# A router, the entry to 32 experts, and row sums of squares, rearranged in a two-network kernel

**Trace summary.** The page is one execution under the profiler, slowest core; times in us unless marked ns, Lnnn a source line. Parts: engine busy times, 40 slices in busy tenths (PEclk is TensorE's granted clock), DMA queues, the critical chain, the costliest instruction groups (busy, mean ns, idle before and its releaser), DMA issues. The chain is left out here.

```text
span 2755.9 us, 36442 instructions
## 1 busy us (share of the span) xinstructions
PE 2460.0 (89%) x15176; PEld 1632.7 (59%) x15176; DVE 762.0 (28%) x1853; ACT 553.6 (20%) x1374; POOL 38.8 (1%) x50
## 2 busy tenths in 40 slices
PE   6999978997978887979887767999999999999998
PEld 4785746686433333423332225877887788678887
DVE  1010345432111110111111003642440325624431
ACT  2110112411111111211111013441110211512110
POOL 0000001000000000000000000100000000100000
PEclk9999999998999998999899888999999999999999
DMA  7132242144699999899999994323333333123432
GB/s 313 63 135 77 95 155 89 60 172 170 255 421 420 407 420 421 326 420 420 421 420 421 421 421 174 121 75 109 139 133 125 134 142 138 46 77 122 153 121 78
DMA packets 86934, 608.35 MB, mean 221 GB/s; under 512 B 9552, under 2 KB 11728, under 8 KB 16080
## 3 DMA queue, kind: packets, MB, share of 16 engines
q1 hardware_dynamic: 86224, 602.49, 55.3%
q0 software_dynamic: 400, 2.46, 0.2%
q10 hardware_dynamic: 144, 1.05, 0.1%
HBM read 604.91 MB, written 1.05 MB: 220 GB/s over the span
## 5 line engine op out<-in xcount | busy, mean ns | idle before, releaser
L500 PE MATMUL bank<-arena,ring 128*128 128x272 f32 (+3 forms) x3200 | 761.7, 400 | 8.2 <-ACT arena L839 4.1
L500 PEld LDWEIGHTS bank<-arena,ring 128*128 128x128 f32 x3200 | 609.7, 191 | 154.1 <-issue 54.5
L2208 PE MATMUL bank<-arena 128*32 128x512 f32 x2184 | 281.0, 632 | 53.2 <-DMA arena<-in_w_e 53.2
L530 PE MATMUL bank<-arena,ring 128*128 128x272 f32 (+2 forms) x1216 | 281.2, 391 | 6.0 <-DVE arena L1666 6.0
L530 PEld LDWEIGHTS bank<-arena,ring 128*128 128x128 f32 x1216 | 233.9, 193 | 49.2 <-DVE arena L1666 6.9
L1542 DVE TENSOR_TENSOR arena<-bank,arena 128x256 f32<-128x256 f32 x56 | 23.8, 424 | 825.3 <-PE bank L2187 825.3
L2208 PE MATMUL bank<-ring,arena 128*32 128x512 f32 x1400 | 180.1, 624 | 49.6 <-DMA ring<-in_w_e 49.3
L2208 PEld LDWEIGHTS bank<-arena 128*32 128x32 f32 x2184 | 60.8, 112 | 214.5 <-DMA arena<-in_w_e 110.8
L1652 DVE SCALAR_TENSOR_TENSOR arena<-arena,par 128x272 f32<-128x272 f32 (+1 forms) x296 | 148.8, 503 | 10.5
L2225 PE MATMUL bank<-arena 128*32 128x256 f32 x1824 | 121.6, 411 | 28.7 <-DMA arena<-in_w_e 26.5
L990 ACT ACTIVATE arena<-bank 32x256 f32<-32x256 f32 x224 | 83.9, 374 | 252.2 <-PE bank L2225 249.8
(11 more groups left out here) (394 smaller groups left out, 2209.0 us busy)
## 6 DMA issues: line engine op xcount, KB each, us to landing
arena<-in_w_e SPq DMA_DIRECT2D x222, 1024.0 KB, 25.9
ring<-in_w_e SPq DMA_DIRECT2D x162, 1024.0 KB, 25.9
ring<-in_w_up SPq DMA_DIRECT2D x44, 1024.0 KB, 4.8
ring<-in_w_l SPq DMA_DIRECT2D x37, 1024.0 KB, 4.8
ring<-in_w_ada SPq DMA_DIRECT2D x24, 1024.0 KB, 6.3
ring<-in_w_proj SPq DMA_DIRECT2D x24, 1024.0 KB, 4.8
ring<-in_w_down SPq DMA_DIRECT2D x32, 704.0 KB, 4.0
ring<-in_w_merge SPq DMA_DIRECT2D x16, 1024.0 KB, 4.7
```

The costliest lines, as they stand in the source:

```text
L500: mm = pe.matmul(o[:, a:n], ring[:, s, k * 256 + c * P:k * 256 + (c + 1) * P], rhs(k), start=(k == 0), stop=(k == KT - 1))
L530: mm = pe.matmul(o[:, a:n], ring[:, s, k * P:(k + 1) * P], rhs(part * kt + k), start=(part == 0 and k == 0), stop=(part == parts - 1 and k ...
L2208: mm = pe.matmul(bank[q * GROUP:(q + 1) * GROUP, 4 + g % 2, :], xe[:, (g // CHUNK) % 2, k, s:s + GROUP], w[:, q * 512:(q + 1) * 512], star ...
```

**Starting point.**

- time, median of 3 runs: 2755.63 us (2755.54 to 2761.25)
- profiled execution, its own time: 2757.8 us
- its span: 2755.9 us
- TensorE products busy: 2460.0 us (89%)
- VectorE busy: 762.0 us (28%)
- ScalarE busy: 553.6 us (20%)
- GpSimd busy: 38.8 us (1%)
- read from memory: 604.91 MB

**Computes.**

```python
def diff_attend(q, k, v, lam):                      # 8 heads, m = 2 maps of width 64
    s = jnp.einsum('bhmqd,bhmkd->bhmqk', q, k) * DH_D ** -0.5
    p = jax.nn.softmax(s, axis=-1)
    a = p[:, :, 0] - lam * p[:, :, 1]
    return jnp.einsum('bhqk,bhkd->bhqd', a, v)

# moe_ffn, in short
logits = xf @ router_w + router_b
top_val, top_idx = lax.top_k(logits, 4)
gate = jax.nn.softmax(top_val, axis=-1)
hcat = xf[tok] @ w1[e] + b1[e]
act = h_glu * jax.nn.sigmoid(1.702 * h_glu) * (h_lin + 1)
y = sum over the four of gate * (act @ w2[e] + b2[e])

# second_block, in short, twice
h = h + rms_norm(mixer(rms_norm(h, pre), *mix), post)
h = h + rms_norm(conv_ffn(rms_norm(h, f_pre), w_up, c_w, c_b, w_down), f_post)
```

**Change tried.** In the attention, each head's scores are products over the 64 partitions of one map, in place of 128 partitions with half of the queries set to zero; the zeroed copies go, and the two maps of a query tile lie side by side. Ahead of the router, squares and their sums are taken tile by tile behind the projection. The router's logits come before the transposes of its input, the products that turn the two biases are moved into items 1 and 2, and three of the first four gathers into item 0. Barriers 5 to 8 are replaced by semaphores of the single steps, and by a barrier that only the branch has. The last gates are turned during the last item, and the last scatter is reported in four steps. In the second network GpSimd adds the squares of tiles 0 to 6 of each of the four results, and TensorE multiplies ones with that sum and with tile 7. A one-element Sqrt is put ahead of those squares.

```diff
+            act.wait_ge(sem("merged"), 1)
+            for k in range(KT):
+                tile_taken(act, at, k % 2 == 1)
+                act.activation(sq2[:, k, :], xT[:, k, :], ACT.Square).then_inc(sem("squares"), 1)
...
             def result_tiles(parts, g, a=0):
 
+                sqrt_table()
...
-            phase(dve, 8)
             for k in range(KT):
+                dve.wait_ge(sem("scattered"), k // 2 + 1)
...
-            for m in range(2):
-                pool.memset(qz[m][64 * (1 - m):64 * (2 - m), :, :], 0.0)
-                pool.tensor_copy(qz[m][64 * m:64 * m + 64, :, :], qd[64 * m:64 * m + 64, :, :])
...
+            def add_squares(step, done, a=0):
+
+                for k in range(1, KT - 1):
+                    pool.wait_ge(sem("squares"), done + k + 1)
+                    pool.tensor_tensor(sqb[:, 0, a:], sqb[:, 0, a:], sqb[:, k, a:], ALU.add).then_inc(sem("square_part"), 1)
+                    pool.wait_ge(sem("square_part"), (KT - 2) * step + k)
+                pool.nop().then_inc(sem("square_sum"), 1)
...
             def d_scores(h):
-                for j in range(4):
-                    m, qt = j // 2, j % 2
+                for qt in range(2):
                     if h >= 1:
-                        pe.wait_ge(sem("probs"), 4 * h + j - 3)
-                    pe.matmul(bank[:, j, :], qz[m][:, h, qt * P:(qt + 1) * P], kd[:, h, :],
-                              start=True, stop=True).then_inc(sem("scores"), 1)
+                        pe.wait_ge(sem("probs"), 4 * h + 2 * qt - 2)
+                    for m in range(2):
+                        pe.matmul(bank[:, 2 * qt + m, :], qd[64 * m:64 * m + 64, h, qt * P:(qt + 1) * P],
+                                  kd[64 * m:64 * m + 64, h, :], start=True, stop=True).then_inc(sem("scores"), 1)
...
-            project(pe, at, 4, lambda k: y1[:, k, :], T)
-            phase(pe, 5)
-
-            norm_sums(pe, at, lambda k: sq2[:, k, :], T)
-            pe.wait_ge(sem("u2_ready"), KT)
+            def x_sum(k):
+                pe.wait_ge(sem("squares"), at.norm + k + 1)
+                mm = pe.matmul(bank[:, NB_NORM, 0:T], ones, sq2[:, k, :], start=(k == 0), stop=(k == KT - 1))
...
+            project(pe, at, 4, lambda k: y1[:, k, :], T, behind=lambda c: x_sum(c - 1) if c >= 1 else None)
+            x_sum(KT - 1)
+            at.norm += KT
+            for k in range(KT):
+                pe.wait_ge(sem("u2_ready"), k + 1)
+                for t in range(TT):
+                    mm = pe.matmul(bank[:, 4, t * NE:(t + 1) * NE], u2T[:, k, t * P:(t + 1) * P], wr[:, k, :],
+                                   start=(k == 0 and t == 0), stop=(k == KT - 1), skip_group_check=True)
...
-            for k in range(2 * KT):
-                mm = pe.matmul(bank[:, 4, k * NE:(k + 1) * NE], b1r[0:NE, k * P:(k + 1) * P], perm[0:NE, 0:NE],
-                               start=True, stop=True)
-            mm.then_inc(sem("b1_turned"), 1)
...
-            for o in range(KT):
-                pe.matmul(bank[:, o // 2, (o % 2) * T:(o % 2 + 1) * T], b2r[0:NE, o * P:(o + 1) * P], pgT[0:NE, :],
-                          start=(o % 2 == 0), stop=True, skip_group_check=True)
-            phase(pe, 6)
...
             pe.wait_ge(sem("sel_ready"), 1)
-            for b in range(4):
-                gather(0, b, 6 + b % 2)
+            pe.wait_ge(sem("most_known"), 1)
+            gather(0, 0, 6)
...
                 for k in range(KT):
+                    if n == 0 and k % 2 == 0 and k < 6:
+                        gather(0, k // 2 + 1, 7 if k % 4 == 0 else 6)
                     if n < NI:
                         w1_step(n, k)
+                    if n == 1 and k < 4:
+                        turn_b1(k)
+                    if n == 2:
+                        add_b2(k)
...
-            phase(pe, 7)
-            most = pe.value_load(most_i[0:1, 0:1], min_val=0, max_val=T)
             with pe.If(most > 0):
+                more_barrier(pe, 1)
...
             def result_sum(out):
 
-                if out >= 1:
-                    row_sum(out - 1)
                 if out == KT - 1:
-                    row_sum(out)
+                    a = at.a
+                    at.post += 1
+                    pe.wait_ge(sem("square_sum"), at.post)
+                    pe.matmul(bank[:, NB_NORM, a:L], ones, sqb[:, 0, a:], start=True, stop=False)
+                    pe.wait_ge(sem("squares"), at.norm + KT)
+                    pe.matmul(bank[:, NB_NORM, a:L], ones, sqb[:, KT - 1, a:], start=False, stop=True)\
+                      .then_inc(sem("norm_sum"), 1)
+                    at.norm += KT
```

More of the change, by code:

```diff
@@ L310 @@
 LATE, LAST = META - 2, META
-LAST_PHASE = 9
+LAST_PHASE = 5
 DECAYS = 6
@@ L573, in phase, with more_barrier @@
             eng.wait_ge(sem("phase"), 4 * n)
+        def more_barrier(eng, n):
+            eng.drain().then_inc(sem("more_phase"), 1)
+            eng.wait_ge(sem("more_phase"), 3 * n)
         def gate_bank(n):
@@ L632, in program @@
         sq8 = take(KT, T, at=work + 2048)
-        qz = [arena[:, a:a + NH_D * T].rearrange("p (a b) -> p a b", a=NH_D)
-              for a in (vm_at - 4 * 2 * T, vm_at + KT * T)]
         gb = og
@@ L644, in program @@
         sq2 = take(KT, T, at=2048)
-        b1r = take(2 * FF, at=4096)
-        b2r = take(D, at=6144)
+        b1r = take(2 * FF, at=2048)
+        b2r = take(D, at=24576)
         ht = take(2, 512, at=4096)
@@ L944, in _, with sqrt_table @@
                 tile_skip(at, n % 2 == 1)
[L945 to L949, removed]
+            def sqrt_table():
+                act.activation(lamc[:, 6:7], cst("eps"), ACT.Sqrt)
+            sqrt_table()
[3 more added lines that the diff above has]
+                act.activation(sq2[:, k, :], xT[:, k, :], ACT.Square).then_inc(sem("squares"), 1)
             norm_root(act, at, rs2, T, D)
@@ L980, in gates_turned @@
                     act.wait_ge(sem("quad_added"), q - 1)
-                act.activation(sgT[:, q % 2, :], bank[:, 7, 0:T], ACT.Copy).then_inc(sem("sgT_ready"), 1)
+                act.activation(sgT[:, q % 2, :], bank[:, 6 if q == QUADS - 1 else 7, 0:T], ACT.Copy)\
+                   .then_inc(sem("sgT_ready"), 1)
             def results(n):
@@ L987, in results @@
                         act.wait_ge(sem("quad_added"), g // QUAD - 1)
+                    elif g // QUAD == 1:
+                        act.wait_ge(sem("ys_cleared"), 2)
                     j = g % QUAD
@@ L1011, in _ @@
                 quad, chunk = quad_due(n), chunk_due(n)
+                if n == 1:
+                    act.wait_ge(sem("bias_step"), 1)
+                    act.activation(b1P[:, :, :], bank[:, 7, :].rearrange("p (a b) -> p a b", a=2 * KT), ACT.Copy)\
+                       .then_inc(sem("pgT_ready"), 1)
+                if n == 2:
+                    act.wait_ge(sem("most_known"), 1)
+                    most = act.value_load(most_i[0:1, 0:1], min_val=0, max_val=T)
                 if 2 <= n:
@@ L1015, in _ @@
                     sigmoid(before[0])
-                if quad is not None:
+                if quad is not None and quad < QUADS - 1:
                     gates_turned(quad)
@@ L1027, in _ @@
                     gathered(chunk, 3, 7)
-            phase(act, 7)
-            most = act.value_load(most_i[0:1, 0:1], min_val=0, max_val=T)
+                if n == NI:
+                    gates_turned(QUADS - 1)
+            sqrt_table()
             with act.If(most > 0):
+                more_barrier(act, 1)
                 with act.Fori(0, MORE) as b:
@@ L1051, in _ @@
                         ins.then_inc(sem("ys_ready"), 1)
+                sqrt_table()
+                more_barrier(act, 2)
             with act.Else():
                 act.nop()
-            phase(act, 8)
             for k in range(KT):
@@ L1237, in _ @@
             conv_silu(CT - 1)
-            phase(act, 9)
+            phase(act, 5)
             def ssm_square(n):
@@ L1408, in _ @@
                 chain(dve.reciprocal(rden[:, :], den[:, h % 2, :]))
-                chain(dve.tensor_scalar(rden[:, 2:4], rden[:, 2:4], lamc[:, 5:6], None, ALU.mult))
+                chain(dve.tensor_scalar(rden[:, 1:4:2], rden[:, 1:4:2], lamc[:, 5:6], None, ALU.mult))
                 for qt in range(2):
-                    chain(dve.tensor_scalar(PA[:, h % 2, qt, :], PA[:, h % 2, qt, :], rden[:, qt:qt + 1], None, ALU.mult))
-                    dve.scalar_tensor_tensor(out=PA[:, h % 2, qt, :], in0=PA[:, h % 2, 2 + qt, :],
-                                             scalar=rden[:, 2 + qt:3 + qt], in1=PA[:, h % 2, qt, :],
+                    chain(dve.tensor_scalar(PA[:, h % 2, 2 * qt, :], PA[:, h % 2, 2 * qt, :], rden[:, 2 * qt:2 * qt + 1], None, ALU.mult))
+                    dve.scalar_tensor_tensor(out=PA[:, h % 2, 2 * qt, :], in0=PA[:, h % 2, 2 * qt + 1, :],
+                                             scalar=rden[:, 2 * qt + 1:2 * qt + 2], in1=PA[:, h % 2, 2 * qt, :],
```

(111 more changed lines are left out.)

18 lines of the change are left out of this document (7 added, 11 removed).

**After the run.** New time over old: 0.9874, so faster.

The changed kernel takes 2722.07 us (median of 4 runs, 2719.45 to 2725.2) beside 2755.59 us before (median of 4): a ratio of 0.9874, 95% interval 0.9859 to 0.9890, 33.5 us less. The profiled execution took 2725.2 us, with a span of 2723.4 us: 32.5 us shorter than the one before.

A forecast was written before the change was run, and what follows sets the result against it. Bound by the weight-load stream (about 420 GB/s) in the experts and by TensorE in the attention and second network. 6 + 8 + 6 + 11 + 3 = 34 us off 2755.6 gives 2722 us, range 2706 to 2738 us.

The forecast's parts named there:

- Attention: Scores of the attention heads: neighbouring products on separate rows may overlap, about 1 us a head, 8 us, else nothing; counted 6.
- Expert entry: Path to the first expert product: bias turning 7.03, bias products 7.19, earlier logits some 3 us; 8 of the 17 counted.
- Leaving the experts: After the last scatter, idle from 1673.8 to 1679.39: two barriers go, additions follow the scatter in four steps; 6 us.
- Second network, sums: Second network: six products with ones of eight saved, four times, 11 us on a busy TensorE.
- The early Sqrt: Second network: an earlier Sqrt table saves about 1 us a time, 3 us.
- forecast of 14 us for the second network: Second network: 11 us from fewer products with ones and 3 us from the earlier Sqrt table.

**Why the prediction came out near, and which steps of it missed.**

The forecast was 2722 us, the time 2722.07 us. That they agree to a tenth is luck: the four runs lie between 2719.45 and 2725.2 us. The sum held, its terms less so: one gave much less than forecast, two gave more, and one was missing.

- **What makes the kernel faster** is no single thing. Laid side by side, the spans differ by 32.5 us: the attention gives 6.9, the way from there to the first free slot of the experts 13.1, of which 2.6 are lost again in the load stream, leaving the experts 9.1, and the second network 6.9, while the profiled execution after was 1.6 us behind before any of it began. The largest causes that a run set apart are the short sums (with the eight products put back alone in the changed kernel it took 2735.3 us, 13.2 more), the barriers behind the experts (with them back alone 2731.2 us, 9.1 more), and the biases ahead of the experts (with them back alone 2729.1 us, 7.1 more). These differences are good to some microseconds only: the kernel before had medians of 2755.6, 2756.1 and 2758.2 us in the sets of runs they come from, and counted by the distance from the kernel before of its own set they are 10.6, 6.5 and 6.5 us.
- **Attention, forecast 6 us as the mean of 8 and nothing: right in mechanism.** The kernel before with this part alone took 2747.2 us, 8.9 less than before. A head fell from 10.49 to 9.17 us, as the eight score instructions take 1.99 us, not 3.60. The same kernel with the new order and products over all 128 partitions kept 10.49 us and gained nothing, so it is the overlap of products on separate rows of the array; products over 32 partitions on the same rows were no cheaper than over 128 (0.45 and 0.43 us an instruction of 256 columns, at the lower clock). The period of "about 10 us" was really 10.5. Six of the eight heads gain; in the changed kernel the attention is 8.3 us shorter, of which 6.9 are left at the first load of the next projection, as the projection ahead of it ran longer at the lower clock.
- **Expert entry, forecast 8 us of 17: right in mechanism, a little small.** The first expert product gained 22.6 - 5.3 = 17.3 us, about the 17 that were counted. Of these, 4.1 us went to the gathers that now run inside the first item (an item is the work on one or two groups of 32 tokens), so the load stream resumed 13.1 us earlier, and 2.6 us were lost again behind that: 13.1 - 2.6 = 10.5 us. With the biases put back ahead of the items 9.6 of the 13.1 us went; the rest was not set apart by a run. That the bias products cost something in items 1 and 2 was foreseen; it was a stall of 2.4 us, since the loads wait for slots that come free every 2.9 to 3.4 us for a time. I had feared much more from the lower clock: the granted clock rose from 0.50 at about 681 us in the changed kernel, ahead of the first expert product, where before it did so at about 700.
- **Leaving the experts, forecast 6 us: measured 9.1.** I had counted the gap of 5.6 us and little more. With the barriers and the late load put back alone, 7.1 us returned. Of the other 2.0 us, 1.1 to 1.3 are the early turn of the last gates: the last scatter starts 1.65 us behind the last expert product, where the kernels without it take 2.7 to 3.0. The rest is the granted clock, and it moves from kernel to kernel: the same way out took 13.2 us in the changed kernel (scatter 3.72 us, squares' sums 5.41 us) and 11.6 us with the biases put back (5.13 and 3.72 us).
- **Second network, sums forecast 11 us: about the size.** In the changed kernel they are worth 12.5 us of trace from the root behind the experts to the end (1062.0 against 1074.5 us with eight products). Between the two kernels without the early Sqrt it is 12.2 us from the first mixer's output weights to the end, the stretch at lower clock left out (841.2 against 853.5), but 4.1 of these are another stretch in which the granted clock was 0.98 and not 0.93. GpSimd was never late: 0.76 us for an addition, in a tile of 7.33 us.
- **The early Sqrt, forecast 3 us: right at the roots, about 1 us from end to end.** A root starts 1.21 us behind the start of its last square and not 2.09 us, as the load of the table no longer stands between them. By the timeline before:

```profile
1903.28 0.40 ACT L1079 ACTIVATE arena<-bank 128x272 f32<-128x272 f32 x1 [7.02 <-PE bank L530]
...
1904.08 1.28 ACT L558 ACT_TABLE_LOAD   x1
1905.37 0.49 ACT L558 ACTIVATE arena<-bank,con 128x272 f32<-128x272 f32 x1
```

and the one after:

```profile
1874.82 0.40 ACT L1095 ACTIVATE arena<-bank 128x272 f32<-128x272 f32 x1 [6.56 <-PE bank L530]
...
1876.03 0.49 ACT L558 ACTIVATE arena<-bank,con 128x272 f32<-128x272 f32 x1 [0.44 <-PE bank L2409]
```

This is the Sqrt's doing and not that of the short sums. With eight products and the early Sqrt it is 1.22 us too, and with short sums and no early Sqrt it is 2.09 us (second result, 2156.36 to 2158.45):

```profile
2137.48 0.40 ACT L1095 ACTIVATE arena<-bank 128x272 f32<-128x272 f32 x1 [9.77 <-PE bank L530]
...
2138.70 0.49 ACT L558 ACTIVATE arena<-bank,con 128x272 f32<-128x272 f32 x1 [0.44 <-PE bank L2384]
```

At four roots this is 3.5 us. What was left of it is less: from the first mixer's output weights to the end, the stretch at lower clock left out, the kernel with eight products took 852.5 us with the early Sqrt and 853.5 without, and the one with short sums 840.6 and 841.2 us. The clock takes part of it back. With eight products it was at 1.00 again 9.3 us behind the second result's root, where without the early Sqrt it took 8.0. With short sums, the first mixer's output projection took 100.4 us at 0.93 and not 96.8 us at 0.98, and all the rest together was 4.2 us shorter.

- **Missing: the lower clock in the second mixer.** The forecast of 14 us for the second network came out as 6.9, since one stretch, the second mixer's scan and its output projection, takes 145.0 us and not 139.0, with a mean granted clock of 0.92 and not 0.98 for the same work. It is long in the traces of all five kernels that have the short sums or the early Sqrt (145.0 to 145.7 us), and 139.0 us in those of the three that have neither; each kernel has one trace. With the eight products back and the early Sqrt left in it was still 145.7 us, so what I took for its cause, that fewer products bring the lower clock, is wrong. What decides it is open; the kernel with the early Sqrt alone was not run.

The forecast was so near by luck: the 6 us lost to the clock and the 2 us that the early Sqrt fell short from end to end were made up by 3 us more on leaving, 2.5 us more on entry and 1 us or more in each of attention and sums.

**What to carry to other kernels.**

Where a load stream sets the time of a stage, count its start from the first slot that comes free, not from the first product, and see whether work moved behind that point slows the slots' release below the rate of the loads. A barrier between a stage that ends tile by tile and one that could begin so can cost more than its visible gap, as it also undoes the overlap: here 8.8 us between two kernels whose last scatter took the same 5.13 us, with a gap of 7.2 us. And a change's gain on TensorE has to be checked in the far stretches too: the granted clock can take part of it back where no instruction was changed.

**What the runs showed of the hardware.**

Four products in 32-bit floating point of 512 columns (eight instructions in the trace) over 64 partitions each, by turns on the two halves of the array's rows and each into a bank of its own, took 1.99 us; four over all 128 partitions took 3.60 us. Fewer rows alone did not make a product cheaper: at a granted clock of 0.50, instructions of 256 columns took 0.45 us each over 32 partitions, one behind the other on the same rows (16 in 7.19 us), and 0.43 us over 128 (10 in 4.31 us). The Trainium skill, "TensorEngine Tiling (Array Packing)", under "Theoretical Speedup", gives up to a factor of 2 for a contract dimension of up to 64; the trace agrees, with 3.60 / 1.99 = 1.81. In its "Gotcha 1: PSUM Pressure" it asks that row tiles write to different banks, which the change does; no run here shows what happens otherwise.

The granted clock of TensorE fell to 0.50, its 1.2 GHz level, behind the same pause in the second mixer in the traces of five kernels (short sums, early Sqrt or both) and stayed at 1.00, its 2.4 GHz level, in those of the other three. The pause is 3.11 us long in all eight (idle before the first product of the scan). The Trainium skill, "TensorE: Matmul & The Clock Gate", in "Part 1: The HAM clock gate", has the clock go by how busy the engine has been of late; the traces fit this, but the length of one pause does not tell which level follows it.
